# Sliding-window attention loop: weight splits for the output projection moved into the loop, and two-row-group matmuls issued one group after the other

**Trace summary.** One profiled execution on the slowest core, in us unless ns is written; L12 is line 12 of the kernel. 1 busy time (PEld: TensorE's weight loads), 2 busy tenths in 40 slices (PEclk: granted clock), 3 DMA queues, 4 the chain that ended last, 5 costly groups with the idle time before them and its releaser, 6 DMA issues.

```text
span 1040.9 us, 19739 instructions
## 1 busy us (share of the span) xinstructions
PE 977.7 (94%) x7559; PEld 930.7 (89%) x7559; DVE 808.4 (78%) x1183; ACT 520.9 (50%) x823; POOL 30.9 (3%) x48
## 2 busy tenths in 40 slices
PE   3598789999999999999999999999898999999997
PEld 2596479999999998877999999999787999999997
DVE  6885986998689997864699868999855599985532
ACT  3344855554432574444655443257847474543433
POOL 4000000000000000000000000003000000000000
PEclk9997979999999999999999999999998899999998
DMA  8971585699759976543269974998403329996500
GB/s 299 380 271 61 165 296 187 213 291 334 252 190 375 341 255 253 183 143 121 82 201 289 329 271 181 381 338 300 157 1 122 123 90 325 325 306 233 194 24 41
DMA packets 144415, 232.19 MB, mean 223 GB/s; under 512 B 6249, under 2 KB 75409, under 8 KB 144353
## 3 DMA queue, kind: packets, MB, share of 16 engines
q1 hardware_dynamic: 142993, 228.75, 63.5%
q0 software_dynamic: 1072, 2.05, 0.9%
q10 hardware_dynamic: 288, 0.54, 0.2%
HBM read 230.27 MB, written 1.05 MB: 222 GB/s over the span
## 4 chain that ended last, share of the span: by engine, by line
PE 75%; DVE 13%; issue 4%; ACT 3%; DMA 3%; SPq 1%; DVEq 0%; ACTq 0%
PE M L1576 18%; PE M L1577 17%; PE M L1578 17%; DVE ACC L991 7%; PE AUX L2109 3%; DVE WL L968 3%; PE AUX L1730 2%; DMA RAW<-in_ada_w 1%; PE M L1594 1%; PE M L1596 1%; DMA RAW<-in_wqkv_a 1%; PE M L1600 1%; PE AUX L1643 1%; PE M L1648 1%; PE M L1643 1%
## 5 line engine op out<-in xcount | busy, mean ns | idle before, releaser
L596 ACT ACTIVATE WH<-RAW 128x2048 fp32r<-128x2048 f32 x136 | 259.0, 1913 | 229.5 <-PE M L1578 74.4
L1576 PE MATMUL M<-XH,WH 128*128 128x256 f32 x1264 | 363.5, 288 | 3.5 <-DVE XL L1065 2.3
L1577 PE MATMUL M<-XL,WH 128*128 128x256 f32 x1264 | 359.7, 285 | 0.0
L968 DVE TENSOR_TENSOR WL<-RAW,WH 128x2048 fp32r<-128x2048 f32 x136 | 309.5, 2285 | 64.5 <-ACT WH L596 64.2
L1578 PE MATMUL M<-XH,WL 128*128 128x256 f32 x1264 | 359.5, 284 | 0.0
L1576 PEld LDWEIGHTS M<-XH,WH 128*128 128x128 f32 x1264 | 244.6, 194 | 5.6 <-issue 3.6
L1577 PEld LDWEIGHTS M<-XL,WH 128*128 128x128 f32 x1264 | 244.8, 194 | 0.2
L1578 PEld LDWEIGHTS M<-XH,WL 128*128 128x128 f32 x1264 | 244.6, 194 | 0.0
L991 DVE SCALAR_TENSOR_TENSOR ACC<-ADA,COND,ACC 128x512 f32<-128x512 f32 x266 | 199.8, 751 | 9.2 <-DMA ADA<-in_ada_w 0.3
L1576 PE MATMUL M<-MH,WH 128*128 (+1 forms) x528 | 149.0, 282 | 2.5 <-DVE WL L968 2.4
L1577 PE MATMUL M<-ML,WH 128*128 (+1 forms) x528 | 147.9, 280 | 0.0
(11 more groups left out here) (279 smaller groups left out, 1337.8 us busy)
## 6 DMA issues: line engine op xcount, KB each, us to landing
ADA<-in_ada_w SPq DMA_DIRECT2D x68, 1024.0 KB, 6.6
RAW<-in_w_gate SPq DMA_DIRECT2D x44, 512.0 KB, 6.1
RAW<-in_w_up SPq DMA_DIRECT2D x44, 512.0 KB, 7.3
RAW<-in_w_down SPq DMA_DIRECT2D x44, 512.0 KB, 7.8
RAW<-in_w_ffn_in SPq DMA_DIRECT2D x44, 512.0 KB, 6.9
RAW<-in_wqkv_b SPq DMA_DIRECT2D x24, 512.0 KB, 5.5
RAW<-in_w_ffn_out SPq DMA_DIRECT2D x22, 512.0 KB, 4.8
RAW<-in_w_in SPq DMA_DIRECT2D x16, 512.0 KB, 8.5
```

The costliest lines, as they stand in the source:

```text
L596: act.activation(WH[:, s, :], RAW[:, s, :], ACT.Copy).then_inc(h_ready, 1)
L968: dve.tensor_tensor(WL[:, s, :], RAW[:, s, :], WH[:, s, :], ALU.subtract).then_inc(l_ready, 1)
L1576: pe.matmul(out_ap, wh, xh, start=start, stop=False, skip_group_check=True)
L1577: pe.matmul(out_ap, wh, xl, start=False, stop=False, skip_group_check=True)
```

**Old kernel.**

- median of 3 runs: 1042.73 us
- profiled execution, its own time: 1042.73 us
- span of its profile: 1040.9 us
- TensorE matmul busy: 977.7 us (94%)
- VectorE busy: 808.4 us (78%)
- ScalarE busy: 520.9 us (50%)
- mean DMA rate: 223 GB/s
- `high` (ScalarE, 128x2048), mean of 136: 1913 ns
- `low` (VectorE, 128x2048), mean of 136: 2285 ns
- granted TensorE clock, 96 to 103 us: 0.50
- granted TensorE clock, 103 to 113.4 us: 0.85
- granted TensorE clock, 133.7 to 140.7 us: 0.50

**Computes.**

```
def block_fn(i):                       # 2 blocks of 128 queries, each against 256 keys
    s = jnp.einsum('bqkgd,bskd->bkgqs', qb, kb).astype(jnp.float32) * scale
    s = jnp.where(valid, s, -jnp.inf)
    sink_col = jnp.broadcast_to(sink_logit, s.shape[:-1] + (1,))
    p = jax.nn.softmax(jnp.concatenate([s, sink_col], axis=-1), axis=-1)[..., :-1]
    o = jnp.einsum('bkgqs,bskd->bqkgd', p.astype(vb.dtype), vb)
...
return out @ w_o                       # 1024 x 1024, then the feed-forward of the layer
```

**Modification.** Two things are changed, both in the first attention. The splits of units 1, 2 and 3 of `wo_a` (`high` on ScalarE, `low` on VectorE) stood behind the loop and now stand at the end of its passes 1, 3 and 5. On TensorE the score and the value products of a pair's two heads were issued interleaved, one head's step beside the other's; now all of head 0 comes ahead of all of head 1. The value products of head 0 now wait for head 0's transposed probabilities alone, where both heads' were waited for.

```
 ScalarE
                 act.wait_ge(sa_o, b + 1)
                 act.activation(XH[:, b, :], AUX[:, 4, :], ACT.Copy).then_inc(hh_ready, 1)
-            for k in range(1, 4):
-                high(U0["wo_a"], k)
+                if b in (1, 3, 5):
+                    high(U0["wo_a"], (b + 1) // 2)
             feed_forward(0)
 VectorE
                 ada_sum(6 + b // 2, 0, rows=range(half, half + KT // 2))
                 attn_low(1, b)
-            low(U0["wo_a"], 1)
+                if b in (1, 3, 5):
+                    low(U0["wo_a"], (b + 1) // 2)
             ada_bias(9)
-            low(U0["wo_a"], 2)
             ada_sum(10, 0)
-            low(U0["wo_a"], 3)
             add_out("wo_a", 0, 0)
 TensorE
             def sa_scores(b):
-                pair = []
                 for e in range(2):
                     rows = slice(HD * e, HD * e + HD)
                     keys = QA[rows, 8, :] if e == b // 4 else KS[rows, :]
-                    pair.append((MB[:, 2 - 2 * (b % 2) + e, :], rows, keys))
-                for bank, rows, keys in pair:
+                    bank = MB[:, 2 - 2 * (b % 2) + e, :]
                     pe.matmul(bank[:, 0:P], QA[rows, b, 0:P], keys[:, 0:P], start=True, stop=False, skip_group_check=True)
-                for bank, rows, keys in pair:
                     pe.matmul(bank[:, P:3 * P], QA[rows, b, P:2 * P], keys, start=False, stop=False, skip_group_check=True)
-                for bank, rows, keys in pair:
                     mm = pe.matmul(bank[:, 0:3 * P], IDB[:, :], MASKA[:, :], start=False, stop=True, skip_group_check=True)
                 mm.then_inc(sa_s, 1)
...
                 kv = slice(HD * (b // 4), HD * (b // 4) + HD)
                 if b >= 1:
                     pe.wait_ge(xin_ready, KT + b)
-                pe.wait_ge(sa_ptc, 2 * b + 2)
-                outs = [AUX[HD * e:HD * e + HD, 4, :] for e in range(2)]
                 for e in range(2):
-                    pe.matmul(outs[e][:, 0:P], VA[:, 0, kv], PT[:, b % 2, e, 0:P], start=True, stop=True, skip_group_check=True)
-                for e in range(2):
-                    pe.matmul(outs[e][:, P:2 * P], VA[:, 0, kv], PT[:, b % 2, e, P:2 * P], start=True, stop=False, skip_group_check=True)
-                for e in range(2):
-                    mm = pe.matmul(outs[e][:, P:2 * P], VA[:, 1, kv], PT[:, b % 2, e, 2 * P:3 * P], start=False, stop=True,
-                                   skip_group_check=True)
+                    pe.wait_ge(sa_ptc, 2 * b + e + 1)
+                    rows = slice(HD * e, HD * e + HD)
+                    o = AUX[rows, 4, :]
+                    pe.matmul(o[:, 0:P], VA[:, 0, kv], PT[:, b % 2, e, 0:P], start=True, stop=True, skip_group_check=True)
+                    pe.matmul(o[:, P:2 * P], VA[:, 0, kv], PT[:, b % 2, e, P:2 * P], start=True, stop=False, skip_group_check=True)
+                    mm = pe.matmul(o[:, P:2 * P], VA[:, 1, kv], PT[:, b % 2, e, 2 * P:3 * P], start=False, stop=True, skip_group_check=True)
                 mm.then_inc(sa_o, 1)
```

**After the run.** New time over old: 1.0164, so slower.

The changed kernel takes 1059.48 us (median of 4 runs, 1056.94 to 1063.43), where the kernel before has 1043.65 us (median of 4 runs). The ratio is 1.0164, 95% interval 1.0137 to 1.019: about 17 us slower (the two medians lie 15.8 us apart). The profiled execution took 1057.87 us, its span is 1056.1 us, 15.2 us longer than that of before.

What follows compares the result with a forecast made beforehand. The prediction took VectorE to bound the attention loop and TensorE the projection and feed-forward behind it. Splits 9.3 plus loop ends 2.0 less 0.5 behind the loop gave 10.8 us, so 1053.5 us, range 1048.5 to 1058.

Steps and rivals of the forecast that it cites:

- VectorE bounds the loop: In the attention loop: VectorE waits about 0.8 us, then works 2.3 us, so three passes grow about 3.1 us each, 9.3 us.
- What leaves the stage behind the loop: Behind the loop: the removed splits lie off the path, as TensorE is idle only 1.2 us in 55; at most 0.5 us won.
- the way to the other side: VectorE's wait vanishes into slack, and 6.9 us less VectorE work behind the loop brings the feed-forward forward, giving 1041.7 us.
- In the middle of the loop TensorE has room: Middle passes: TensorE has room for products one head after the other, above all once VectorE is slower.
- a lower clock: In the loop: slower passes could lower TensorE's clock further; given no size of its own, it widened the range.
- The ends of the loop: First and last passes: TensorE, at half clock, is in the chain; 1 us on each end, 2 us in all.
- Scores and values: On TensorE: issuing heads one after the other costs about 0.6 us more for a pair's scores, about as much for its values.

**Why the prediction was wrong: direction right, TensorE's share mis-sized.**

The prediction said 1053.5 us (1048.5 to 1058), slower by 10.8 us; measured were 1059.48 us, ratio 1.0164, about 17 us slower, and 15.2 us from one profile to the other.

**Main cause of the outcome.** Two costs that meet. VectorE bounds this loop (9.61 busy of 10.1 us in two passes), and the three weight splits were put into it: moved alone they make the kernel 7.5 us slower. And the scores of a pair's two heads, issued one head after the other, take 2.3 us instead of 1.4 us at full clock and 4.1 us instead of 2.4 us at half clock. At full clock that stays hidden behind VectorE; at half clock VectorE, which takes the scores' maxima, waits for it. The order alone costs 3.7 us, nearly all at the loop's entry, where the clock is 0.50 in any case. With both, the clock is at 0.50 while TensorE computes the scores behind a split, as it is with the splits alone, and the passes behind the first two splits take 6.9 us where they take 5.2 us with either part alone. In the profiles, cut so that what lies ahead of the loop is left out, the 13.4 us are 7.8 for the splits in the loop, 3.3 for the scores at the entry and 3.5 for the remaining growth of the loop, above all both parts together, less 1.2 us that come back behind the loop.

**Step by step.**

- *VectorE bounds the loop; the split's ScalarE half makes it wait 0.8 us and then its own 2.3 us are added, 3.1 us a pass.* Right for two of the three: the wait was 0.76 us, the split 2.29 us, the pass grew by 3.05 us. Mis-sized for the third, which grew by 1.56 us. In before, VectorE was idle there for 1.35 us, waiting for a reduction on TensorE, and the split filled that. So the term was 7.7 and not 9.3 us. I had taken the balance of two passes in the middle for all of them.
- *What leaves the stage behind the loop is worth at most 0.5 us, since TensorE bounds it.* Nearly right: the part behind the loop shrank by 0.3 us with the splits moved alone and by 1.2 us with the whole change, while 6.9 us of VectorE work had left it. So the way to the other side, in which that work brings back all that the loop loses and more, was far off.
- *In the middle of the loop TensorE has room for the scores one after the other, above all once VectorE is slower.* This step failed. The room was read at a clock of 1.00, and I took a slower VectorE for more room. It came the other way round: with the splits in the loop TensorE waits 1.8 us for probabilities that VectorE, busy with its split, holds up, and the granted clock, 1.00 in the same passes before, is 0.50 during the scores that follow. The prediction named a lower clock as a risk for the range, with no price. Together with the order it cost 3.4 us, 1.7 us in each of two passes. That the clock during the scores is the cause is shown: with nine filler matmuls behind each split, order and splits unchanged, the clock still fell to 0.50 but was back at 1.00 ahead of the scores, after 3.4 us in place of 10.2 us, and these passes took 5.62 and 5.61 us instead of 6.91 and 6.92. The other 0.4 us of each are as much as the filler put the scores back (0.36 us). What makes the clock fall at its moment stays open: in the changed kernel it fell once just ahead of TensorE's wait and once just behind it. The Trainium skill, "TensorE: Matmul & The Clock Gate", section "Loop structure matters more than you think", says that the loop nest decides whether matmuls stay at the fast clock. By that rule the splits, moved into the loop, can slow products that they do not touch, and the trace agrees: the clock is 0.65 and 0.50 in the two passes behind a split, where two passes of before had 1.00.
- *The ends of the loop, at half clock, cost 1 us each.* Right in kind, wrong in size and place. The entry cost 3.1 us with the order changed alone: the maxima of pairs 1 and 2 wait 1.99 and 1.27 us for the scores, where they waited 0.30 and 0.52 us with the heads interleaved. The exit cost nothing (3.35 us in both kernels between VectorE's halves of the last two pairs' outputs), as there are no scores left in it and VectorE's sums cover the values.
- *Scores and values cost about 0.6 us each when not interleaved.* The scores cost 0.95 us at full clock (2.31 against 1.36 us) and 1.7 us at half (4.09 against 2.40 us). The values' order is worth about 0.5 us at most in all: with the values alone interleaved again the kernel stayed 17.0 us slower, with the scores alone interleaved again it was 6.3 us slower. The Trainium skill, "TensorE: Matmul & The Clock Gate", section "Why this matters for your kernels", says that matmuls in distinct row groups run concurrently. The trace agrees as long as they are neighbours in the program: interleaved, the two heads' 64x256 products start 0.01 us apart, one head after the other 2.01 us at half clock.
- *The sum.* Splits 9.3 for 7.8, ends 2 for 3.3, both parts together 0 for 3.5, behind the loop 0.5 for 1.2 us. The terms missed in both directions, and by luck the first two nearly cancel (1.5 us too much, 1.3 us too little). The 3.5 us that the sum lacked are most of its error, but not all: the 13.4 us of the profiles on top of 1042.73 us would give 1056.1 us, still inside the range. The 3.3 to 3.4 us from there to the measured 1059.48 us lie outside what the prediction added up: 1.8 us ahead of the loop, 0.9 us by which the median of the kernel before came out higher with a fourth run, and 0.6 us by which the medians lie further apart than the two profiles.

What stays open: 1.8 us of the 15.2 us between the two profiles lie ahead of the loop, where the code is the same and the clock was another (1.00 and 0.82 up to 85 us). Whether the clock is their cause is not shown: other kernels with this code ahead passed the same mark at 90.05 us with a clock of 0.96. Whether the splits would be free in a pass where VectorE does no other sums was not tried.

**What to carry to other kernels.**

Before work is moved into a loop, read which engine is full there, pass by pass: the same split cost next to nothing behind the loop (0.3 to 1.2 us came back for all three), 3.05 us in a pass where VectorE was full and 1.56 us in one where it had waited. Work that slows the bounding engine does not give the others room for free: here TensorE had half clock for its next scores, which then took 1.8 times as long (4.09 against 2.31 us), so slack for TensorE is to be read at half clock as well. Matmuls that each use half of the array's rows should stay neighbours in the program where anything waits for them: it is worth 1.7 us per pair of heads here at half clock, and is hidden at full clock.

**What of the hardware was not expected.**

Extra matmuls made a kernel faster. Nine bf16 matmuls of 384 columns behind each split, which compute nothing that is used, took the granted clock of the passes that follow from 0.65 and 0.50 to 1.00 and 0.97 and the passes from 6.9 to 5.6 us. They did not stop the clock from falling to 0.50; behind them it came back after 3.4 us where it had taken 10.2 us.

In the changed kernel the second pass behind a split ran at a clock of 0.50 throughout and the first at 0.65, and both took the same 6.9 us: what counts here is the clock during the 4.1 us of the scores, which was 0.50 in the first too, and not the mean of the pass.
